# Routing in an MoE layer: expert numbers replaced by size as the order in which experts get their rows

## The chip, the cores and the metric

One NeuronCore of a Trainium2 chip runs the whole program. The metric is the device time of one launch in microseconds (us). The kernel before took 3481.39 us in the median of three runs (3467.72 to 3481.64).

## The reference, cut to what matters

One decoder layer for 2048 prompt tokens and 64 sample tokens (D = 1024, float32): attention and a chunked gating MLP, an output projection, then a mixture of 32 SwiGLU experts (four groups of eight; each token goes to one group and two experts of it), and a last RMSNorm. Attention and projections take the first two thirds of the time and are untouched here. What matters is this part of it:

```
def routed_experts(t, expert, gate, w_eg, w_eu, w_ed):     # t: 2112 tokens, expert: 2112 x 2
    order = jnp.argsort(flat_e)                            # assignments by expert
    counts = jnp.bincount(flat_e, length=N_EXPERTS)
    ...                                                    # each expert's rows padded to whole blocks
    yb = (silu(xblk @ w_eg[e]) * (xblk @ w_eu[e])) @ w_ed[e]   # w_eg, w_eu: 1024x512, w_ed: 512x1024
    return out.at[row_tok].add(yb * row_w)                 # each token sums its two experts' rows
```

Any placing of experts gives the same sums, so the order of the experts is free. With the reference's own inputs the 4224 assignments fall on experts 0 to 31 as 168, 164, 104, 402, 27, 61, 282, 144, 42, 42, 21, 69, 7, 14, 78, 59, 88, 64, 27, 714, 374, 165, 201, 113, 56, 7, 87, 55, 95, 44, 133, 317. In units of 64 rows, each expert rounded up, that is

```
3 3 2 7 1 1 5 3   1 1 1 2 1 1 2 1   2 1 1 12 6 3 4 2   1 1 2 1 2 1 3 5      sum 82
```

## The kernel before, in words

The program is a chain of stages; the last three are `routing`, `experts` and `combine`. Each stage is a `Block` in which every engine has its own instruction stream, and the stages don't overlap: the next begins when all engines have ended the one before. All orders are written out by hand, with semaphores between the engines.

`routing` (line 1479 on) turns the router's logits into tables. It is nearly all VectorE. `Chain.link` issues an instruction and makes VectorE wait for its completion before the next; `Chain.step` issues it without that wait. SyncE first loads four constants (L1561), `first` the last: a 32 x 32 table of ones where e' < e, broadcast to 128 partitions. VectorE and TensorE wait for all four. Then VectorE picks groups and experts, TensorE counts (L1576, L1577), and VectorE makes `nb`, the units of each expert (L1650). `start` (L1652) is the sum of the units of all lower-numbered experts, `end` is `start + nb` (L1653). The 82 units are cut into two streams: `half` is 41 (L1656), stream 0 has units 0 to 40 and stream 1 units 41 to 81. A block is 64 rows of a unit of stream 0 and 64 rows of a unit of stream 1; `uid` (L1659, L1660) holds the unit of each block in both streams. `be` is the expert of each such unit: the number of experts whose `end` is not above it (L1664, L1666), at most 31 (L1667). `fresh` is 1 where a block's expert in a stream is not the one of the block before (L1671), and in the first block. Blocks are worked in pairs, 21 pairs here, so 42 blocks, b0 to b41. In b41 stream 0 has unit 41 (which stream 1 works on in b0) and stream 1 unit 82, which is empty.
After that the destination row of each assignment is computed (L1677 to L1701), one-hot tables are made (L1704, L1710), and TensorE multiplies them (L1582) into `row_token`, the token of each row.

`experts` (line 1716 on) works through the blocks. `wg`, `wu` and `wd` in SBUF each hold one expert's 2 MB matrix per stream, with no second buffer. TensorE's order for block b is: 32 gate matmuls of b (L1855), 32 up matmuls of b (L1855), transposes of x of b+1 (L1848), 32 down matmuls of b-1 (L1883), transposes of h of b (L1871). SyncE's order for block b is `load_g(b)`, `load_u(b)`, `store_y(b-3)`, `load_d(b-1)`. `load` (L1789) looks at `fresh` for each stream: where it is 1 it issues a DMA of one 2 MB matrix, else it only increments the semaphore. Each load first waits until the matmuls that read the same buffer have ended:

```
def load_g(b):
    waited(sp, gate_done, b)      # all gates before b have ended
def load_u(b):
    waited(sp, up_done, b)
def load_d(b):
    waited(sp, y_done, b)         # all downs before b have ended
```

TensorE waits for both streams' weights before it begins the gate, up or down of a block. After the last pair `finish` issues `load_d(41)` and the last three stores. GpSimd gathers the rows of x for each block by indirect DMA, ScalarE and VectorE move results out of PSUM. `combine` gathers for each token its two rows of y from the scratch in HBM, adds them with their gates, adds the residual and normalises.

Of the kernel before, what the change touches and what calls it, by code (L numbers as in the profile page):

```python
# [22 lines left out]
ALU = mybir.AluOpType  # L23
ACT = mybir.ActivationFunctionType
AX = mybir.AxisListType
ds = bass.ds

P = 128
# [16 lines left out]
NE = NEG_G * EPG  # L45
# [9 lines left out]
NB = 2 * NPAIR  # L55
# [509 lines left out]
def constants():  # L565

    f = np.float32
# [8 lines left out]
    s = np.arange(ST)  # L576
# [11 lines left out]
    for b in range(DB):  # L588
# [4 lines left out]
    e = np.arange(NE)  # L593
# [10 lines left out]
        "c_mask_p": mask_p,  # L604
        "c_before": (t[:, None] < t[None, :]).astype(f),
        "c_iota": np.tile(np.arange(P, dtype=f), (P, 1)),
        "c_first": (e[None, :] < e[:, None]).astype(f).reshape(1, NE * NE),
        "c_tok": (np.arange(P)[:, None] + np.array([SEQ] + [P * i for i in range(NT)])[None, :]).astype(f),
    }

# [868 lines left out]
def routing(nc, io, mem, r):  # L1479
# [8 lines left out]
    with ExitStack() as ctx:  # L1488
        def sb(name, shape, dt=F32):
            return ctx.enter_context(nc.sbuf_tensor(name, shape, dt))  # L1490

        def sem(name):
            return ctx.enter_context(nc.semaphore(name))
# [5 lines left out]
        before = sb("before", [P, P])  # L1499
        ones = sb("ones", [P, P])  # L1500
        iota = sb("iota", [P, P])
        first = sb("first", [P, NE, NE])
        tok = sb("tok", [P, T])
        m1 = sb("rt_m1", [P, T])
        g_sum = sb("rt_gsum", [P, T])
# [13 lines left out]
        nb = sb("rt_nb", [P, NE])  # L1519
        cmp_b = sb("rt_cmp_b", [P, NE, MAXU])  # L1520
        cmp_f = sb("rt_cmp_f", [P, NE, NE])
        start = sb("rt_start", [P, NE])
        end = sb("rt_end", [P, NE])
# [11 lines left out]
        cmp_h = sb("rt_cmp_h", [P, NB])  # L1535
        uid = sb("rt_uid", [1, 2, NB])
        be = sb("rt_be", [1, 2, NB])
        fresh = sb("rt_fresh", [1, 2, NB])
        live = sb("rt_live", [1, NPAIR])
        cmp_e = sb("rt_cmp_e", [1, 2 * NB, NE])  # L1540
        ps = ctx.enter_context(nc.psum_tensor("rt_ps", [P, 4, 512], F32))
        ps_tok = ctx.enter_context(nc.psum_tensor("rt_ps_tok", [P, 512], F32))

        params_in = sem("rt_params_in")
# [11 lines left out]
        with nc.Block() as block:  # L1556
            @block.sync
            def _(sp):
                for dst, src in ((before, io["c_before"]), (iota, io["c_iota"]), (tok, io["c_tok"]),
                                 (first, io["c_first"].broadcast_to([P, NE * NE]).rearrange("p (a b) -> p a b", a=NE))):  # L1560
                    sp.dma_start(dst[:], src).then_inc(params_in, 16)  # L1561

            @block.scalar
# [6 lines left out]
            @block.tensor  # L1570
            def _(pe):
                pe.wait_ge(chosen, 1)
                pe.wait_ge(params_in, 64)
                flat = both[:].rearrange("p t e -> p (t e)")
                for n, w in enumerate((before, ones)):
                    pe.matmul(ps[:, 2 * n, 0:512], w[:], flat[:, 0:512], start=True, stop=True)  # L1576
                    last = pe.matmul(ps[:, 2 * n + 1, 0:T * NE - 512], w[:], flat[:, 512:T * NE], start=True, stop=True)  # L1577
                last.then_inc(counted, 1)
                for k in range(2):
                    pe.wait_ge(pair_ready, k + 1)  # L1580
                    for t in range(T):
                        last = pe.matmul(ps_tok[:, 0:NB], oh_row[:, k, t, :], oh_blk[:, k, t, :], start=(k == t == 0),  # L1582
                                         stop=(k == 1 and t == T - 1))
                last.then_inc(pair_done, 1)

            @block.vector
            def _(dve):
                v = nc.vector
                c = Chain(dve, own)
# [11 lines left out]
                    c.link(v.tensor_tensor(onehot, iota[:, 0:n].unsqueeze(1).to_broadcast([P, T, n]), spread(m1[:], n),  # L1601
                                           ALU.is_equal))

                dve.wait_ge(params_in, 64)
                c.link(v.memset(ones[:], 1.0))
                lgg = lg[:, :, 0:NEG_G]
                first_max(lgg, NEG_G, g_sum[:], cand_g[:], oh_g[:])
# [36 lines left out]
                for t in range(T):  # L1644
# [3 lines left out]
                c.link(v.tensor_tensor(cmp_b[:], nb[:].unsqueeze(2).to_broadcast([P, NE, MAXU]),  # L1648
                                       iota[:, 0:MAXU].unsqueeze(1).to_broadcast([P, NE, MAXU]), ALU.is_gt))
                c.link(v.tensor_reduce(nb[:], cmp_b[:], AX.X, ALU.add))  # L1650
                c.link(v.tensor_tensor(cmp_f[:], first[:], nb[:].unsqueeze(1).to_broadcast([P, NE, NE]), ALU.mult))
                c.link(v.tensor_reduce(start[:], cmp_f[:], AX.X, ALU.add))  # L1652
                c.link(v.tensor_tensor(end[:], start[:], nb[:], ALU.add))  # L1653

                c.link(v.tensor_tensor(cmp_h[:], iota[:, 0:2 * NB:2], end[:, NE - 1:NE].to_broadcast([P, NB]), ALU.is_lt))
                c.link(v.tensor_reduce(half[:], cmp_h[:], AX.X, ALU.add))  # L1656

                c.step(v.tensor_scalar(skip[:], half[:], -float(P), float(UNIT), ALU.mult, ALU.add))
# [2 lines left out]
                c.link(v.tensor_tensor(live[:], iota[0:1, 0:NB:2], half[0:1, :].to_broadcast([1, NPAIR]), ALU.is_lt))  # L1661
                c.link(v.tensor_reduce(m1[0:1, 0:1], live[:], AX.X, ALU.add))
                c.step(v.tensor_copy(r["pairs"][:], m1[0:1, 0:1]))
                c.link(v.tensor_tensor(cmp_e[:], uid[:].rearrange("p s b -> p (s b)").unsqueeze(2).to_broadcast([1, 2 * NB, NE]),  # L1664
                                       end[0:1, :].unsqueeze(1).to_broadcast([1, 2 * NB, NE]), ALU.is_ge))
                c.link(v.tensor_reduce(be[:].rearrange("p s b -> p (s b)"), cmp_e[:], AX.X, ALU.add))  # L1666
                c.link(v.tensor_scalar(be[:], be[:], float(NE - 1), None, ALU.min))  # L1667
                c.step(v.memset(r["unit_expert"][:], 0))
                c.step(v.memset(r["fresh"][:], 0))
                c.step(v.memset(fresh[:, :, 0:1], 1.0))  # L1670
                c.link(v.tensor_tensor(fresh[:, :, 1:NB], be[:, :, 1:NB], be[:, :, 0:NB - 1], ALU.is_gt))  # L1671
                for s in range(2):
                    at = slice(s * (NB + 2), s * (NB + 2) + NB)
                    c.step(v.tensor_copy(r["unit_expert"][:, at], be[:, s, :]))
# [593 lines left out]
```

## Time and profile before

| What | Value |
|---|---|
| median of three runs | 3481.39 us (3467.72 to 3481.64) |
| the profiled execution, its own time | 3463.04 us |
| its span in the trace | 3461.5 us, 1.5 us less |
| TensorE busy | 2957.7 us, 85% of the span |
| VectorE, ScalarE, GpSimd busy | 40%, 28%, 13% |
| first gate matmul of b0, last down matmuls | 2339.88 us, 3339.55 us |
| loads of w_exp_gate, w_exp_up, w_exp_down | 33 each, 2048 KB each |
| their median landing | 10.5, 11.8, 9.9 us |
| stores of y | 42, 512 KB each |

Times in the trace are microseconds from the start of the span. The chain of work that ended last, as the page follows it, covers only the last stage, since it is cut at the stages' boundaries; so the stages before are read from waits and from the order of time.

### The profile page before, as it was taken

To read this page: it belongs to the slowest core of one execution; us is meant where nothing else is said; L and a number is where in the kernel's file an instruction comes from. 1 tells how busy PE (TensorE), PEld (TensorE's weight loads), DVE (VectorE), ACT (ScalarE), POOL (GpSimd) and SP (SyncE) were. 2 spreads that over 40 slices of the span, in tenths; PEclk is the share of its full clock that TensorE was granted. 3 is DMA by queue.
4 is the path that set the end of the run, shared out by engine and by line. 5 is a ranking of instruction groups with operands and counts; after the bars stand their busy time and mean duration, and the time that the engine had idled before them with its cause. 6 is when DMAs were issued, how large, how long until landed. Compare 5 with 4: busy or idle time off the path is not lost. (4 is left out here: it accounts for less than half of the span.)

```text
span 3461.5 us, 54799 instructions
## 1 busy us (share of the span) xinstructions
PE 2957.7 (85%) x17860; PEld 1499.6 (43%) x17860; DVE 1378.3 (40%) x2706; ACT 971.3 (28%) x2216; POOL 443.0 (13%) x781
## 2 busy tenths in 40 slices
PE   5799999996798899999997899729999999889960
PEld 1244444444565566666655355423333333333320
DVE  2223322223666777877886445460000000000009
ACT  0122222223455566666654011100111111001114
POOL 0000000001332222222221000000000000000015
PEclk8899999997999999999999999859999999999985
DMA  9410110005998787786664653215452848999838
GB/s 346 155 37 36 45 45 36 36 30 198 323 334 285 273 281 253 254 268 216 230 211 147 192 172 133 78 57 185 156 179 97 303 155 303 400 375 343 307 141 336
DMA packets 278852, 688.24 MB, mean 199 GB/s; under 512 B 29056, under 2 KB 30336, under 8 KB 278520
## 3 DMA queue, kind: packets, MB, share of 16 engines
q1 hardware_dynamic: 208592, 456.18, 38.3%
q0 software_dynamic: 64528, 218.54, 17.6%
q10 hardware_dynamic: 5528, 11.02, 0.9%
q8 instruction: 102, 1.67, 0.2%
q14 instruction: 102, 0.84, 0.1%
HBM read 605.26 MB, written 80.37 MB: 198 GB/s over the span
## 5 line engine op out<-in xcount | busy, mean ns | idle before, releaser
L420 PE MATMUL z<-w_in_sb,hT 128*128 128x512 f32 (+1 forms) x1360 | 601.0, 602 | 0.7 <-ACT hT L455 0.7
L420 PEld LDWEIGHTS z<-w_in_sb,hT 128*128 128x128 f32 (+1 forms) x1360 | 254.8, 189 | 322.8 <-issue 320.4
L833 POOL DMA_DIRECT2D v_ring<-cache_v x512 | 276.2, 539 | 789.9 <-issue 788.1
L910 PE MATMUL ps_turned<-ident,k_ring 128*128 128x128 f32 x2048 | 300.4, 285 | 57.5 <-DMA k_ring<-cache_k 48.2
L1855 PE MATMUL e_gu<-wu,xT 128*64 128x512 f32 x1344 | 303.3, 605 | 20.4 <-DMA wu<-w_exp_up 20.4
L1855 PE MATMUL e_gu<-wg,xT 128*64 128x512 f32 x1344 | 301.4, 601 | 21.0 <-DMA wg<-w_exp_gate 20.3
L1883 PE MATMUL e_y<-wd,ehT 128*64 128x512 f32 x1344 | 299.4, 598 | 12.8 <-DMA wd<-w_exp_down 11.3
L910 PEld LDWEIGHTS ps_turned<-ident,k_ring 128*128 128x128 f32 x2048 | 229.6, 144 | 169.4 <-issue 87.8
L1008 ACT ACTIVATE kTs<-ps_turned 128x512 f32<-128x512 f32 x384 | 227.7, 599 | 205.3 <-PE ps_turned L910 204.7
L1926 DVE TENSOR_TENSOR hh<-e_gu,sg 128x512 f32<-128x512 f32 x42 | 29.0, 691 | 622.6 <-PE e_gu L1855 622.6
L1034 ACT ACTIVATE p_probs<-p_scores,neg_chunk_max 128x512 f32<-128x512 f32 (+3 forms) x320 | 196.5, 622 | 81.9 <-DVE neg_chunk_max L1151 81.2
L1855 PEld LDWEIGHTS e_gu<-wu,xT 128*64 128x64 f32 x1344 | 100.6, 140 | 217.2 <-issue 217.2
L1150 DVE TENSOR_REDUCE chunk_max<-p_scores 128x2 f32<-128x1024 f32 (+3 forms) x160 | 170.4, 1065 | 52.0 <-PE p_scores L948 49.7
L1855 PEld LDWEIGHTS e_gu<-wg,xT 128*64 128x64 f32 x1344 | 96.0, 138 | 197.1 <-issue 196.2
L1883 PEld LDWEIGHTS e_y<-wd,ehT 128*64 128x64 f32 x1344 | 95.6, 137 | 187.2 <-issue 185.4
L948 PE MATMUL p_scores<-kT,q_tile 64*128 64x512 f32 (+3 forms) x640 | 163.9, 589 | 10.9 <-ACT p_probs L1034 5.8
L1928 DVE COPY ehT<-e_h 128x512 f32<-128x512 f32 x42 | 29.0, 692 | 338.7 <-PE e_h L1871 338.7
L1900 ACT ACTIVATE xT<-e_x 128x1024 f32<-128x1024 f32 x43 | 44.0, 1023 | 409.2 <-PE e_x L1848 409.2
L936 PE MATMUL ps_o<-v_ring,pT 128*32 128x128 f32 x4096 | 139.2, 277 | 7.3 <-DVE pT L1112 7.3
L1347 PE MATMUL p_w<-w_out_sb,oaT 128*128 128x512 f32 (+1 forms) x272 | 128.9, 618 | 18.5 <-ACT oaT L1396 17.7
L919 PE MATMUL ps_s<-kTs,q_all 128*32 128x512 f32 x1024 | 138.8, 614 | 0.2 <-ACT probs L1015 0.2
L968 PE MATMUL p_o<-V,aT 128*128 128x128 f32 x1088 | 137.5, 282 | 0.6 <-ACT aT L1049 0.6
(302 smaller groups left out, 3347.0 us busy)
## 6 DMA issues: line engine op xcount, KB each, us to landing
v_ring<-cache_v POOLq DMA_DIRECT2D x512, 256.0 KB, 4.5
k_ring<-cache_k SPq DMA_DIRECT2D x512, 256.0 KB, 4.1
wg<-w_exp_gate SPq DMA_DIRECT2D x33, 2048.0 KB, 10.5
wu<-w_exp_up SPq DMA_DIRECT2D x33, 2048.0 KB, 11.8
wd<-w_exp_down SPq DMA_DIRECT2D x33, 2048.0 KB, 9.9
scratch_y<-y SPq DMA_DIRECT2D x42, 512.0 KB, 9.8
kT<-w_ada SPq DMA_DIRECT2D x6, 2048.0 KB, 16.1
V<-w_ada SPq DMA_DIRECT2D x6, 2048.0 KB, 16.2
```

The source lines that it names most:

```text
L420: last = pe.matmul(z[0:R, c, :], hT[:, k, 0:R], w[:, k, c * 512:(c + 1) * 512], start=(k == 0), stop=(k == KD - 1))
L833: eng.dma_start(ring[:, u, j, :], cache[0, ds(page, 1)].rearrange(layout)).then_inc(arrived[u], 16)
L910: last = pe.transpose(turned("turn_k", n, h)[:, j * P:(j + 1) * P], k_ring[:, n % K_RING, j, h * P:(h + 1) * P], ident[:])
L919: last = pe.matmul(ps_s[32 * h:32 * h + 32, :], q_all[:, n // STEPS, h, :], kTs[:, n % 2, h, :], start=True, stop=True, skip_group_check=True)
L936: last = pe.matmul(ps_o[32 * h:32 * h + 32, 0:DV], pT[:, n % 2, j, 32 * h:32 * h + 32], v_ring[:, n % V_RING, j, h * DV:(h + 1) * DV], sta ...
L948: last = pe.matmul(ps_c[:, m, 0:width(g, c)], q[rows, i % 2, h, :], kT[rows, h, c * CW:c * CW + width(g, c)], start=True, stop=True)
L968: last = pe.matmul(ps_v[:, 0:DV], aT[:, (n + c) % A_RING, j, :], V[:, 4 * c + j, h * DV:(h + 1) * DV], start=(c == 0 and j == 0), stop=(c ...
L1008: nc.scalar.activation(kTs[:, n % 2, h, :], turned("turn_k", n, h), ACT.Copy)\
L1034: nc.scalar.activation(p_probs[:, g % 2, m, c * CW:c * CW + width(g, c)], ps_c[:, m, 0:width(g, c)], ACT.Exp, bias=nm[:, g % 2, m, c:c + 1 ...
L1150: chain.link(v.tensor_reduce(p_mx[:, :, c], ps_c[:, :, 0:wd], AX.X, ALU.max))
L1855: last = pe.matmul(ps_gu[rows, n, :], xT[:, k, rows], w[:, s, k, :], start=(k == 0), stop=(k == KD - 1), skip_group_check=True)
L1883: last = pe.matmul(ps_y[rows, half, :], hT[:, k, rows], wd[:, s, k, half * 512:(half + 1) * 512], start=(k == 0), stop=(k == KF - 1), skip ...
```

## The change

The experts get their places by descending number of units, and by ascending number where units are equal. `key` is 32 times the units minus the expert's number; `start` becomes the sum of the units of all experts with a greater key. As experts no longer lie in the order of their numbers, a unit's expert can't be found by counting `end`s: for each unit and expert a 0 or 1 says whether start <= unit < end, this is multiplied by the expert's number and summed. The clamp to 31 is gone, `fresh` asks for another expert instead of a greater one, and the number of all units is summed directly. The table `first` and its load are gone.

```diff
--- before.py
+++ after.py
@@ -604,7 +604,6 @@
         "c_mask_p": mask_p,
         "c_before": (t[:, None] < t[None, :]).astype(f),
         "c_iota": np.tile(np.arange(P, dtype=f), (P, 1)),
-        "c_first": (e[None, :] < e[:, None]).astype(f).reshape(1, NE * NE),
         "c_tok": (np.arange(P)[:, None] + np.array([SEQ] + [P * i for i in range(NT)])[None, :]).astype(f),
     }
 
@@ -1499,7 +1498,6 @@
         before = sb("before", [P, P])
         ones = sb("ones", [P, P])
         iota = sb("iota", [P, P])
-        first = sb("first", [P, NE, NE])
         tok = sb("tok", [P, T])
         m1 = sb("rt_m1", [P, T])
         g_sum = sb("rt_gsum", [P, T])
@@ -1538,6 +1536,9 @@
         fresh = sb("rt_fresh", [1, 2, NB])
         live = sb("rt_live", [1, NPAIR])
         cmp_e = sb("rt_cmp_e", [1, 2 * NB, NE])
+        cmp_l = sb("rt_cmp_l", [1, 2 * NB, NE])
+        total = sb("rt_units", [P, 1])
+        key = sb("rt_key", [P, NE])
         ps = ctx.enter_context(nc.psum_tensor("rt_ps", [P, 4, 512], F32))
         ps_tok = ctx.enter_context(nc.psum_tensor("rt_ps_tok", [P, 512], F32))
 
@@ -1556,8 +1557,7 @@
         with nc.Block() as block:
             @block.sync
             def _(sp):
-                for dst, src in ((before, io["c_before"]), (iota, io["c_iota"]), (tok, io["c_tok"]),
-                                 (first, io["c_first"].broadcast_to([P, NE * NE]).rearrange("p (a b) -> p a b", a=NE))):
+                for dst, src in ((before, io["c_before"]), (iota, io["c_iota"]), (tok, io["c_tok"])):
                     sp.dma_start(dst[:], src).then_inc(params_in, 16)
 
             @block.scalar
@@ -1570,7 +1570,7 @@
             @block.tensor
             def _(pe):
                 pe.wait_ge(chosen, 1)
-                pe.wait_ge(params_in, 64)
+                pe.wait_ge(params_in, 48)
                 flat = both[:].rearrange("p t e -> p (t e)")
                 for n, w in enumerate((before, ones)):
                     pe.matmul(ps[:, 2 * n, 0:512], w[:], flat[:, 0:512], start=True, stop=True)
@@ -1601,7 +1601,7 @@
                     c.link(v.tensor_tensor(onehot, iota[:, 0:n].unsqueeze(1).to_broadcast([P, T, n]), spread(m1[:], n),
                                            ALU.is_equal))
 
-                dve.wait_ge(params_in, 64)
+                dve.wait_ge(params_in, 48)
                 c.link(v.memset(ones[:], 1.0))
                 lgg = lg[:, :, 0:NEG_G]
                 first_max(lgg, NEG_G, g_sum[:], cand_g[:], oh_g[:])
@@ -1648,11 +1648,16 @@
                 c.link(v.tensor_tensor(cmp_b[:], nb[:].unsqueeze(2).to_broadcast([P, NE, MAXU]),
                                        iota[:, 0:MAXU].unsqueeze(1).to_broadcast([P, NE, MAXU]), ALU.is_gt))
                 c.link(v.tensor_reduce(nb[:], cmp_b[:], AX.X, ALU.add))
-                c.link(v.tensor_tensor(cmp_f[:], first[:], nb[:].unsqueeze(1).to_broadcast([P, NE, NE]), ALU.mult))
+                c.step(v.tensor_reduce(total[:], nb[:], AX.X, ALU.add))
+                c.link(v.tensor_scalar(key[:], nb[:], float(NE), None, ALU.mult))
+                c.link(v.tensor_tensor(key[:], key[:], iota[:, 0:NE], ALU.subtract))
+                c.link(v.tensor_tensor(cmp_f[:], key[:].unsqueeze(1).to_broadcast([P, NE, NE]),
+                                       key[:].unsqueeze(2).to_broadcast([P, NE, NE]), ALU.is_gt))
+                c.link(v.tensor_tensor(cmp_f[:], cmp_f[:], nb[:].unsqueeze(1).to_broadcast([P, NE, NE]), ALU.mult))
                 c.link(v.tensor_reduce(start[:], cmp_f[:], AX.X, ALU.add))
                 c.link(v.tensor_tensor(end[:], start[:], nb[:], ALU.add))
 
-                c.link(v.tensor_tensor(cmp_h[:], iota[:, 0:2 * NB:2], end[:, NE - 1:NE].to_broadcast([P, NB]), ALU.is_lt))
+                c.link(v.tensor_tensor(cmp_h[:], iota[:, 0:2 * NB:2], total[:].to_broadcast([P, NB]), ALU.is_lt))
                 c.link(v.tensor_reduce(half[:], cmp_h[:], AX.X, ALU.add))
 
                 c.step(v.tensor_scalar(skip[:], half[:], -float(P), float(UNIT), ALU.mult, ALU.add))
@@ -1661,14 +1666,16 @@
                 c.link(v.tensor_tensor(live[:], iota[0:1, 0:NB:2], half[0:1, :].to_broadcast([1, NPAIR]), ALU.is_lt))
                 c.link(v.tensor_reduce(m1[0:1, 0:1], live[:], AX.X, ALU.add))
                 c.step(v.tensor_copy(r["pairs"][:], m1[0:1, 0:1]))
-                c.link(v.tensor_tensor(cmp_e[:], uid[:].rearrange("p s b -> p (s b)").unsqueeze(2).to_broadcast([1, 2 * NB, NE]),
-                                       end[0:1, :].unsqueeze(1).to_broadcast([1, 2 * NB, NE]), ALU.is_ge))
+                units = uid[:].rearrange("p s b -> p (s b)").unsqueeze(2).to_broadcast([1, 2 * NB, NE])
+                c.step(v.tensor_tensor(cmp_e[:], units, start[0:1, :].unsqueeze(1).to_broadcast([1, 2 * NB, NE]), ALU.is_ge))
+                c.link(v.tensor_tensor(cmp_l[:], units, end[0:1, :].unsqueeze(1).to_broadcast([1, 2 * NB, NE]), ALU.is_lt))
+                c.link(v.tensor_tensor(cmp_e[:], cmp_e[:], cmp_l[:], ALU.mult))
+                c.link(v.tensor_tensor(cmp_e[:], cmp_e[:], iota[0:1, 0:NE].unsqueeze(1).to_broadcast([1, 2 * NB, NE]), ALU.mult))
                 c.link(v.tensor_reduce(be[:].rearrange("p s b -> p (s b)"), cmp_e[:], AX.X, ALU.add))
-                c.link(v.tensor_scalar(be[:], be[:], float(NE - 1), None, ALU.min))
                 c.step(v.memset(r["unit_expert"][:], 0))
                 c.step(v.memset(r["fresh"][:], 0))
                 c.step(v.memset(fresh[:, :, 0:1], 1.0))
-                c.link(v.tensor_tensor(fresh[:, :, 1:NB], be[:, :, 1:NB], be[:, :, 0:NB - 1], ALU.is_gt))
+                c.link(v.tensor_tensor(fresh[:, :, 1:NB], be[:, :, 1:NB], be[:, :, 0:NB - 1], ALU.not_equal))
                 for s in range(2):
                     at = slice(s * (NB + 2), s * (NB + 2) + NB)
                     c.step(v.tensor_copy(r["unit_expert"][:, at], be[:, s, :]))
```

## Rows read from the trace of the kernel before

**Rows 1.** Waits, 2325 to 3345 us: who <- for whom: us, times, longest.

```profile
PE e_gu L1855 <- DMA wu<-w_exp_up: 20.4, 7, 3.7
PE e_gu L1855 <- DMA wg<-w_exp_gate: 20.3, 6, 8.2
PE e_y L1883 <- DMA wd<-w_exp_down: 11.3, 7, 3.5
```

**Rows 2.** TensorE timeline, gates b12, b13, b24, b29, b34, b41: start, duration.

```profile
2607.75 7.09 PE L1855 MATMUL e_gu<-wg,xT 128*64 128x512 f32 x32
...
2630.26 7.09 PE L1855 MATMUL e_gu<-wg,xT 128*64 128x512 f32 x32
...
2886.92 7.09 PE L1855 MATMUL e_gu<-wg,xT 128*64 128x512 f32 x32
...
3025.23 7.09 PE L1855 MATMUL e_gu<-wg,xT 128*64 128x512 f32 x32
...
3157.87 7.09 PE L1855 MATMUL e_gu<-wg,xT 128*64 128x512 f32 x32
...
3315.44 7.09 PE L1855 MATMUL e_gu<-wg,xT 128*64 128x512 f32 x32
```

**Rows 3.** TensorE's timeline, gate and up of b16; in brackets the idle time before.

```profile
2699.67 7.09 PE L1855 MATMUL e_gu<-wg,xT 128*64 128x512 f32 x32 [1.81 <-DMA wg<-w_exp_gate]
2710.48 8.78 PE L1855 MATMUL e_gu<-wu,xT 128*64 128x512 f32 x32 [3.72 <-DMA wu<-w_exp_up]
```

**Rows 4.** Windows; last three columns: granted clock, DMA share, GB/s.

```profile
3049.00:3078.00 29.00, 24.64 (x112) 9.19 (x114) 1.17 (x2) 2.61 (x3) 1.13 (x2) 0.94 1.01 373
3225.00:3248.00 23.00, 23.00 (x114) 8.31 (x115) 1.38 (x2) 3.13 (x4) 1.13 (x2) 1.00 0.95 328
```

**Rows 5.** SyncE's timeline: loads issued for b0 (down), b36 and b37 (gate).

```profile
2360.93 2.38 SPq L1789 DMA_DIRECT2D wd<-w_exp_down  x2
...
3190.04 0.38 SPq L1789 DMA_DIRECT2D wg<-w_exp_gate  x1
...
3211.58 0.38 SPq L1789 DMA_DIRECT2D wg<-w_exp_gate  x1
```

**Rows 6.** TensorE's timeline: up of b0, up of b1, down of b0.

```profile
2350.68 7.09 PE L1855 MATMUL e_gu<-wu,xT 128*64 128x512 f32 x32 [2.21 <-DMA wu<-w_exp_up]
...
2366.82 7.04 PE L1855 MATMUL e_gu<-wu,xT 128*64 128x512 f32 x32
...
2375.04 7.09 PE L1883 MATMUL e_y<-wd,ehT 128*64 128x512 f32 x32 [0.15 <-DMA wd<-w_exp_down]
```

**Rows 7.** TensorE's timeline at the end: downs of b40 and b41.

```profile
3330.35 7.09 PE L1883 MATMUL e_y<-wd,ehT 128*64 128x512 f32 x32
...
3339.55 7.09 PE L1883 MATMUL e_y<-wd,ehT 128*64 128x512 f32 x32 [1.52 <-SPq L1791]
```

**Rows 8.** DMA issues from 3291 to 3312 us: KB each, us to landing.

```profile
wd<-w_exp_down SPq DMA_DIRECT2D x1, 2048.0 KB, 7.8
```

**Rows 9.** TensorE's timeline at the end of routing.

```profile
2304.37 14.75 PE L1582 MATMUL rt_ps_tok<-rt_oh_blk,rt_oh_row 128*128 128x50 f32 x68 [41.27 <-DVE rt_oh_blk L1710]
```

**Rows 10.** VectorE's timeline: its first instruction of routing.

```profile
2243.61 0.17 DVE L1605 MEMSET ones<- 128x128 f32 x1 [5.15 <-DMA first<-c_first]
```

**Rows 11.** SyncE's timeline: the issue of the third constant.

```profile
2239.59 0.42 SPq L1561 DMA_DIRECT2D tok<-c_tok  x1
```

**Rows 12.** The tile tok: its landing.

```profile
DMA to landing us min/median/max: 1.9/1.9/1.9
```

**Rows 13.** VectorE's timeline in routing.

```profile
2268.48 0.18 DVE L1647 TENSOR_SCALAR rt_nb<-rt_off 128x32 f32<-128x32 f32 x1
...
2271.28 1.23 DVE L1651 TENSOR_TENSOR rt_cmp_f<-first,rt_nb 128x1024 f32<-128x1024 f32 x1
...
2275.26 3.47 DVE L1664 TENSOR_TENSOR rt_cmp_e<-rt_uid,rt_end 1x3200 f32<-1x3200 f32 x1
...
2282.27 0.20 DVE L1667 TENSOR_SCALAR rt_be<-rt_be 1x100 f32<-1x100 f32 x1
```

## The prediction, made before the changed kernel was run

> **What bounds the kernel now.** Read first the page's shares by engine, then the waits between the end of routing and the end of the expert stage, then TensorE's timeline of that stage, and last the SP queue's issues and landings. The reader is to see that TensorE is the bound of the expert stage and that what it loses there are waits for weights: 20.4 us for up weights, 20.3 for gate weights (8.2 of them at the start) and 11.3 for down weights [rows 1]. Without such a wait a block takes 22.51 us from one gate to the next (2630.26 - 2607.75) [rows 2]. Blocks are numbered b0 to b41 here. From the gate of b12 (2607.75) to that of b41 (3315.44) are 707.69 us, and 29 x 22.51 = 652.8, so weights cost 54.9 us there [rows 2].
>
> Where? A block can need new weights in one stream ("single", 3 loads of 2 MB), in both ("double", 6 loads) or in neither. The list of units (in the section on the reference) puts the new experts of stream 0 at b0, 3, 6, 8, 15, 16, 17, 22, 25 to 28, 30, 31, 32, 34, 35, 37, 38, 39, and of stream 1 at b0, 10, 16, 19, 23, 25, 26, 27, 29, 30, 32, 33, 36: 33 loads of each kind, as many as the profile's table has. Doubles after b0 are b16, 25, 26, 27, 30, 32. All stalls lie around these. From b24's gate (2886.92) to b29's (3025.23): 138.31 - 5 x 22.51 = 25.8 us for three doubles. b29 to b34 (3157.87): 132.64 - 112.55 = 20.1 us for two. The rest, 54.9 - 25.8 - 20.1 = 9.0 us, is b16 alone [rows 2]. Singles cost nothing: b34 to b41 keep the pitch exactly (157.57 / 7) [rows 2], though b34 to b39 each need new weights and the DMA engines are 0.95 busy with them, against 1.01 at 373 GB/s around the double b30 [rows 4].
>
> **What the change does to the loads.** Sorted by units the experts have 12, 7, 6, 5, 5, 4, five times 3, seven times 2, fourteen times 1; 82 units, so half is still 41 and the blocks still 42. Stream 0 is new at b0, 12, 19, 25, 30, 35, 39. Stream 1 starts with the last unit of a 3-unit expert and is new at b0, 1, 4, 7, 10, then 13, 15, 17, 19, 21, 23, 25, then b27 to b40 each. Unit 82, which nobody owns (stream 1 of b41), used to be clamped to expert 31, the expert already loaded; now no interval holds it, the sum gives expert 0, `not_equal` calls it fresh, and a load of weights that nobody needs follows. That is 34 loads of each kind. Doubles after b0: b19, 25, 30, 35, 39: five instead of six, never next to each other.
>
> **Term 1, doubles.** b16 is the pattern of an isolated double: its gate waits 1.81, its up 3.72 and takes 8.78 [rows 3] where an undisturbed up takes 7.09 [rows 6], and the rest, 1.8, falls to its down weights; 9.0 us in all. b30, 35 and 39 lie among singles: between the 9.0 of b16 and the 10.0 of the pair; I take 9.3 each, 27.9. b19 and b25 have no load in the next block, so their down weights compete with less: between 1.81 + 3.72 + 1.69 = 7.2 (b16 without its down wait) and 9.0; I take 8.0, 16.0 in both. Sum 43.9 (between 3 x 9.0 + 14.4 = 41.4 and 3 x 10.0 + 18 = 48). Against 54.9 that is -11.0 (between -13.5 and -7).
>
> **Term 2, b1.** b1 used to need nothing. Its single comes in the one place without a down stage between two blocks' work. Stream 1's load is issued 2.6 us after its release (by the pitch the gate of b35 ends at 3157.87 + 22.51 + 7.09 = 3187.47, the load for b36 goes out at 3190.04), stream 0's 1.6 (3209.98 and 3211.58) [rows 2, 5]. b0's up ends at 2357.8 (2350.68 + 7.09) [rows 6], so b1's up weights are asked for at 2360.4 and land 8 to 10 us later (7.8 is the landing of one alone [rows 8]), at 2368.4 to 2370.4, where up started at 2366.82 [rows 6]: 1.5 to 3.5 us. Queued behind them are b0's two down loads, which now took from 2360.93 [rows 5] to 2374.9, where down started on them [rows 6]: 2 MB more at the 373 GB/s of the busiest stretch [rows 4] are 5.6 us, minus the earlier start of 0.5: down starts about 5.1 us late, which contains the wait before it. +5 (between +3 and +7; b1's gate weights, asked for at about 2351 and wanted at 2359.9, may add a part of one).
>
> **Term 3, the end.** The last down weights can only be asked for when b40's down has ended, at 3330.35 + 7.09 = 3337.44, since the buffer is shared. Now the last down starts at 3339.55, after SP has merely counted [rows 7]. After the change SP issues a load at 3337.4 + 2.6 = 3340.0; alone on the DMA engines such a load takes 7.8 us [rows 8], so the last down starts at 3347.8: +8.3. TensorE has then idled for about 10 us, and 32 matmuls after a shorter gap took 8.78 [rows 3] instead of 7.09: +1.5. Behind this load on SP's queue stand the stores of y of b39 and b40, and ScalarE's copy of b41 waits for the first; issued at about 3341 they are done before the last down ends. Nothing hides the load itself, since the store of y and the whole last stage follow: +9.8 (between +8, no slower matmuls, and +11.5). The Trainium skill, page "DMA: Bandwidth & Descriptors", section "Anatomy of one DMA", fits a transfer as about 2.0 us fixed plus its bytes at 436 GB/s; by that a load of 2 MB is an estimated 6.8 us, and the sum would be 1.0 us less. The row, 7.8 us, is longer than the rule and decides.
>
> **Term 4, routing.** It is one chain of VectorE instructions while TensorE waits (41.27 us before the token matmuls) [rows 9], so each added instruction counts in full. Three more passes over 1x3200 elements (`is_lt`, two `mult`): by the row of the same shape 3.47 each, with about 0.03 to the next 3.50: 10.5. One `is_gt` over 128x1024: 1.23 + 0.04. Key, multiply and subtract: 0.18 + 0.04 each; total of units: some 0.1, as it isn't waited for. Away: the clamp, 0.2 and its gap, and 0.1 because the first compare isn't waited for: 0.35 [rows 13]. Sum 10.5 + 1.27 + 0.44 + 0.1 - 0.35 = +12.0 (between 11.5 and 12.5; the replaced multiply and the `not_equal` cost as before). The load of `first` goes: VectorE started at 2243.61 with its landing; now the last to land is `tok`, issued at 2239.59 and there after 1.9 us, 2241.5 [rows 10 to 12]: -2.1 (between -2.1 and -0.5, should something else be late). Term 4 is +9.9.
>
> Moved rows: y lands in other places of the scratch, and the last stage gathers by row as before: 0, within 1 us either way.
>
> **Sum.** -11.0 + 5 + 9.8 + 9.9 = +13.7 us. The profiled execution took 3463.04 us, so 3476.7 by its measure. The median of the three runs shown, 3481.39, is 18.4 us above that execution and one of them is near it; on the median the forecast is 3481.39 + 13.7 = 3495.1, say 3495 us, +0.39%. Differences under 0.5% (17.4 us) I call no change.
>
> **The rivals.**
> *Faster.* One mechanism: a double costs so much today only because of its neighbours (b25 to 27 in a row, b30 and b32 with b31 between). Outside the doubles the change adds 24.7 us; so it is faster as soon as five doubles cost under 54.9 - 24.7 = 30.2 us, 6.0 each. For it: the DMA engines stood at 1.01 around b30 [rows 4], and b18, 20, 24, 26 will be without loads. Against it: b16, with no load in b11 to b14 and none in b18, cost 9.0, and its gate and up terms alone are 7.2. At 3 us each the time would be 3481.4 + 24.7 - 39.9 = 3466. Chance 0.07.
> *The long single run chokes.* From b27 to b41 each block loads, all in stream 1, whose issues come about 1 us later than stream 0's [rows 5]. If a double's backlog never drains and each of the fifteen blocks waits about 1 us, it is +28, 3510. For it: 0.95 of the DMA engines in a single block [rows 4]. Against it: b34 to b39 keep the pitch, b36 among them a stream-1 load. Chance 0.15.
> *One of the new costs is not there.* b1's or the last block's load is hidden, or the measured routing makes no such load. Without the tail it is +3.9, 3485; without b1 +8.7, 3490. The change would still not pay. For it: the counts must be exact to the unit for both. Against it: the 33 loads and every stall fall where the list puts them. Chance 0.10.
> *The forecast*, +8 to +20: 0.68.
>
> **How the numbers follow.** Adding the ends of the terms gives from +6 (-13.5 + 3 + 8 + 9.4 - 1) to +24.5 (-7 + 7 + 11.5 + 12 + 1). The runs themselves lie up to 14 us apart (3467.72 to 3481.64), so a median can come out as low as 3463 + 14 = 3477. Range 3476 to 3507, which leaves out the faster rival and the worst of the choking one. Slower by over 0.5%: a quarter of the forecast's 0.68 and nearly all of the choking 0.15: 0.31. Faster by over 0.5%: most of the 0.07, 0.05. Within: 0.64.
>
> **What would show each step.** Term 1: the gate pitch of 22.51 from b2 to b18, stalls only around b19, 25, 30, 35, 39, about 9 us each; wrong if singles in b27 to b41 stall. Term 2: down of b0 about 5 us late after b0's gate. Term 3: the last down starting about 10 us after b40's down, on the landing of w_exp_down, as a 34th load. Term 4: three passes of 3.47 us, and VectorE starting on `tok`. The prediction is wrong if the stretch from b3's gate to b41's is not some 11 us shorter, or if the routing chain is longer by anything far from 10 us.

## The result

The changed kernel takes 3498.36 us in the median of seven runs (3491.34 to 3504.61), the kernel before 3481.64 (3467.72 to 3485.73). The ratio is 1.0061 with a 95% interval of 1.0043 to 1.0078: slower by 0.6%, some 21 us (the two medians lie 16.7 us apart). The forecast was 3495 us, +0.39%. Of the three outcomes to which the prediction gave chances, the measured ratio falls under "slower by over 0.5%" (0.31) and not under the likeliest, "within 0.5%" (0.64); its interval begins at 0.43%, so the two can't be told apart with certainty.

The spans of the two profiled executions, 3461.5 and 3496.8 us, differ by 35.3 us, and 14.65 of these lie ahead of the last router logits, in code that is the same in both. Two more profiles of the kernel before (e9, e12 below) show how much that part moves by itself: the last logits began to be written at 2238.3 us in the first profile and at 2262.4 and 2248.4 us in these. So the comparison begins at the last logits:

| Piece, us | before | changed | difference | forecast |
|---|---|---|---|---|
| last logits to VectorE's start of routing | 5.34 | 3.33 | -2.0 | -2.1 |
| start of routing to `row_token` | 75.56 | 87.50 | +11.9 | +12.0 |
| `row_token` to gate of b0 | 20.71 | 21.27 | +0.6 | 0 |
| gate of b0 to gate of b3 | 65.27 | 70.13 | +4.9 | +5 |
| gate of b3 to gate of b41 | 910.29 | 904.55 | -5.7 | -11.0 |
| gate of b41 to end of last down | 31.20 | 43.30 | +12.1 | +9.8 |
| last stage | 114.86 | 113.80 | -1.1 | 0 |
| sum | 1223.23 | 1243.88 | +20.7 | +13.7 |

The profile after. First the waits of the expert stage, against [rows 1] (who waits <- for whom: total us, times, longest). There is one gate wait more, as many up waits, and two fewer down waits, of which one is 11.2 us long:

```profile
PE e_gu L1862 <- DMA wg<-w_exp_gate: 23.2, 7, 8.4
PE e_y L1890 <- DMA wd<-w_exp_down: 17.6, 5, 11.2
PE e_gu L1862 <- DMA wu<-w_exp_up: 17.6, 7, 3.7
```

VectorE's timeline in routing, against [rows 10, 13] (start us, duration). It begins on `tok`, and the passes over 1x3200 elements stand in a row, 3.51 us apart:

```profile
2256.25 0.17 DVE L1605 MEMSET ones<- 128x128 f32 x1 [3.13 <-DMA tok<-c_tok]
...
2284.42 1.22 DVE L1654 TENSOR_TENSOR rt_cmp_f<-rt_key 128x1024 f32<-128x1024 f32 x1
...
2293.06 3.47 DVE L1671 TENSOR_TENSOR rt_cmp_l<-rt_uid,rt_end 1x3200 f32<-1x3200 f32 x1
2296.57 3.48 DVE L1672 TENSOR_TENSOR rt_cmp_e<-rt_cmp_e,rt_cmp_l 1x3200 f32<-1x3200 f32 x1
2300.08 3.48 DVE L1673 TENSOR_TENSOR rt_cmp_e<-rt_cmp_e,iota 1x3200 f32<-1x3200 f32 x1
```

TensorE at the start of the stage, b1's gate and up and b0's down, against [rows 6]. b1 waits twice for its new weights, and its up then runs 8.79 us:

```profile
2385.53 7.09 PE L1862 MATMUL e_gu<-wg,xT 128*64 128x512 f32 x32 [1.35 <-DMA wg<-w_exp_gate]
2394.83 8.79 PE L1862 MATMUL e_gu<-wu,xT 128*64 128x512 f32 x32 [2.22 <-DMA wu<-w_exp_up]
...
2405.03 7.09 PE L1890 MATMUL e_y<-wd,ehT 128*64 128x512 f32 x32 [0.39 <-DMA wd<-w_exp_down]
```

TensorE around two doubles, against [rows 3]: b19's gate and up, alone among free blocks (the next gate follows at 2824.98 and then the pitch holds), and b30's gate, up and down inside the run of singles:

```profile
2796.81 7.09 PE L1862 MATMUL e_gu<-wg,xT 128*64 128x512 f32 x32 [1.41 <-DMA wg<-w_exp_gate]
2807.63 8.78 PE L1862 MATMUL e_gu<-wu,xT 128*64 128x512 f32 x32 [3.74 <-DMA wu<-w_exp_up]
...
3061.71 8.41 PE L1862 MATMUL e_gu<-wg,xT 128*64 128x512 f32 x32 [3.44 <-DMA wg<-w_exp_gate]
3072.49 7.09 PE L1862 MATMUL e_gu<-wu,xT 128*64 128x512 f32 x32 [2.38 <-DMA wu<-w_exp_up]
...
3105.07 8.78 PE L1890 MATMUL e_y<-wd,ehT 128*64 128x512 f32 x32 [1.96 <-DMA wd<-w_exp_down]
```

Gates of b3 and b41, against [rows 2]; the difference is 904.55:

```profile
2435.15 7.09 PE L1862 MATMUL e_gu<-wg,xT 128*64 128x512 f32 x32
...
3339.70 7.09 PE L1862 MATMUL e_gu<-wg,xT 128*64 128x512 f32 x32
```

The end, against [rows 7]: downs of b40 and b41. The load between them goes out on SP at 3364.24, 2.5 us after the first has ended, and the second waits for it. The third line is that load among the DMA issues from 3360 to 3380 us (KB, us from issue to landing), against [rows 8]:

```profile
3354.61 7.09 PE L1890 MATMUL e_y<-wd,ehT 128*64 128x512 f32 x32
...
3373.47 9.53 PE L1890 MATMUL e_y<-wd,ehT 128*64 128x512 f32 x32 [11.19 <-DMA wd<-w_exp_down]
...
wd<-w_exp_down SPq DMA_DIRECT2D x1, 2048.0 KB, 9.0
```

### The profile page after: what moved, and what is told of

The parts are those of the page before. It is cut to its first block and busy times, and to the rows that moved or that the text cites. A ratio compares the mean times of both kernels' runs of the same rounds, so it can differ in the third digit from the quotient of the medians.

```text
span 3496.8 us, 54824 instructions
## 1 busy us (share of the span) xinstructions
PE 2973.5 (85%) x17860; PEld 1503.4 (43%) x17860; DVE 1389.9 (40%) x2712; ACT 973.2 (28%) x2216; POOL 443.7 (13%) x781
## 3 DMA queue, kind: packets, MB, share of 16 engines
q0 software_dynamic: 64528, 218.54, 17.4%
## 6 DMA issues: line engine op xcount, KB each, us to landing
scratch_y<-y SPq DMA_DIRECT2D x42, 512.0 KB, 10.4
```

## The experiments

All pieces below, in us, are those of the table above. Where the text says what a double cost, it is what it added to the pitch of 22.51 us, summed over the gates that it delayed. The pieces are from one profiled execution of each kernel; the ratios are from all of its runs and also contain what the stages ahead of routing varied by.

| Kernel | ratio to before, 95% | start of routing to `row_token` | b0 to b3 | b3 to b41 | b41 to end |
|---|---|---|---|---|---|
| before (first profile) | 1 | 75.56 | 65.27 | 910.29 | 31.20 |
| e9, e12: before again | one run each | 75.53, 75.53 | 65.73, 65.17 | 907.82, 916.10 | 31.19, 31.19 |
| changed (first profile) | 1.0061 (1.0043 to 1.0078) | 87.50 | 70.13 | 904.55 | 43.30 |
| e10: changed again | one run | 87.52 | 70.36 | 905.45 | 43.14 |
| e1: changed, old order | 1.0065 (1.0040 to 1.0090) | 87.51 | 65.59 | 917.72 | 43.08 |
| e2: changed, no tail load | 1.0030 (1.0007 to 1.0052) | 87.98 | 70.40 | 904.80 | 31.18 |
| e3: changed, no load for b1 | 1.0037 (1.0016 to 1.0058) | 87.65 | 64.99 | 905.89 | 43.73 |
| e4: changed, stream 1 issued first | 1.0034 (1.0018 to 1.0051) | 87.52 | 70.11 | 898.57 | 42.58 |
| e5: before, experts found late | 0.9971 (0.9948 to 0.9994) | 67.36 | 65.12 | 917.92 | 31.19 |
| e6: changed, experts found late | 1.0021 (0.9999 to 1.0043) | 77.10 | 70.49 | 905.46 | 43.29 |
| e7: stream 1 ascending | 0.9883 (0.9841 to 0.9925) | 88.46 | 70.17 | 868.84 | 31.19 |
| e8: all that helped | 0.9839 (0.9793 to 0.9885) | 71.04 | 69.47 | 867.56 | 31.08 |
| e11: before, stream 1 issued first | 0.9999 (0.9986 to 1.0011) | 75.53 | 65.11 | 917.83 | 31.08 |

**e1: the new instructions with the old order.**

```diff
-                c.link(v.tensor_scalar(key[:], nb[:], float(NE), None, ALU.mult))
+                c.link(v.tensor_scalar(key[:], nb[:], 0.0, None, ALU.mult))
```

> The changed kernel with a key that ignores the units (0 x units - number): all its new instructions, but the experts lie in the order of their numbers as before, so the loads of b0 to b40 are those of before; the empty unit of b41 still asks for expert 0. My ledger (routing +9.9, order -5.7 and b1 +4.9, tail +12.1): against the kernel before, routing +9.9, first gate to gate of b3 65.3 us as before, gate of b3 to gate of b41 910.3 as before, from there to the end of the last down 43 instead of 31; in all +22, nothing gained over the changed kernel. Rival: the order itself is what makes the changed kernel slower (a long single run that chokes): then this is clearly faster than the changed kernel, by 8 us or more.

Every piece came as expected but one: b3 to b41 took 917.7, not 910.3, though the loads are those of before. Since the old order costs no less than the new one, the rival falls: the order is not what slows the changed kernel. Against the changed kernel, which has the same instructions and the same load at b41, the old order costs 13.2 us more from b3 to b41 and 4.5 us less at the start, which is what the new order is worth. That the same loads cost 7 us more than in the first profile led to e9 and e12.

**e2: no load for the empty unit.**

```diff
+                c.step(v.tensor_tensor(owned[:], uid[:], total[0:1, :].unsqueeze(1).to_broadcast([1, 2, NB]), ALU.is_lt))
                 c.link(v.tensor_tensor(fresh[:, :, 1:NB], be[:, :, 1:NB], be[:, :, 0:NB - 1], ALU.not_equal))
+                c.link(v.tensor_tensor(fresh[:], fresh[:], owned[:], ALU.mult))
```

> The changed kernel with fresh set to 0 for units that no expert owns (one compare and one multiply on 1x100 more, 0.5 us), so b41 loads nothing. Theory (the load of the last down weights is fully exposed): gate of b41 to end of last down 31.2 us instead of 43.3, so 12 us less there, 11.6 in all, and 33 loads. Rival (the end waits for the stores of y or the slower matmuls anyway): under 5 us less.

TensorE's last down of e2. It again waits only for SP's count, and 12.1 us are gone from the piece; the pieces ahead of it stay, but for the 0.5 us of the two added instructions, and the last stage took 118.0 us instead of 113.8 (see the end):

```profile
3369.79 7.09 PE L1893 MATMUL e_y<-wd,ehT 128*64 128x512 f32 x32 [1.51 <-SPq L1801]
```

**e3: no load for b1** (half of the rows of b1 to b3 are computed with the weights of another expert).

```diff
+                c.link(v.memset(fresh[:, 1:2, 1:2], 0.0))
```

> The changed kernel without the load of stream 1 for b1 (fresh set to 0 there, so that half block is computed with the wrong weights until b4). Theory: first gate to gate of b3 65.3 us instead of 70.1, the rest as in the changed kernel. Rival (the start of the stage is slower for another reason, such as the order of gathers): 70 stays.

5.1 us went from that piece alone. The same three instructions as above, with no wait for weights left:

```profile
2387.88 7.09 PE L1863 MATMUL e_gu<-wg,xT 128*64 128x512 f32 x32 [0.68 <-ACT xT L1908]
2394.80 7.04 PE L1863 MATMUL e_gu<-wu,xT 128*64 128x512 f32 x32
...
2402.92 7.09 PE L1891 MATMUL e_y<-wd,ehT 128*64 128x512 f32 x32
```

**e4: the other stream's loads first.**

```diff
-                    for s in range(2):
+                    for s in (1, 0):
                         at = ds(b + s * (NB + 2), 1)
```

> The changed kernel with the two streams' loads issued in the other order (stream 1 first), nothing else. In the changed kernel the doubles among singles cost 11.2, 10.2 and 12.5 us, those alone 7.1 and 8.1. Theory A (stream 1's loads go out about 1 us later than stream 0's, and in the single run all are stream 1's): the three fall to about 9 each, b1's term from 4.9 to about 4, the last load by 1 us. Theory B (the single run itself fills the DMA engines, and a double comes on top of loads still under way): the three stay at 10 to 12.5, and only the start and the end gain 1 us each.

The doubles b30, b35 and b39 cost 9.5, 9.2 and 9.0, 27.6 together. In the five profiles of the changed kernel's order with stream 0 first (changed, e2, e3, e6, e10) the three cost 33.9, 34.4, 33.3, 34.1 and 36.8 together. The two alone, b19 and b25, stayed (15.5 against 13.3 to 17.2). The last piece fell by 0.7 us, to 42.58. That speaks for theory A; it rests on one profile of e4, and the gain of 1 us at b1 did not come. The ratios of e4 and of the changed kernel (1.0034 and 1.0061) point the same way, but their intervals just overlap. b30 there, its gate, its up, and its down:

```profile
3070.74 9.91 PE L1862 MATMUL e_gu<-wg,xT 128*64 128x512 f32 x32 [3.82 <-DMA wg<-w_exp_gate]
3081.52 7.09 PE L1862 MATMUL e_gu<-wu,xT 128*64 128x512 f32 x32 [0.87 <-DMA wu<-w_exp_up]
...
3113.78 7.09 PE L1890 MATMUL e_y<-wd,ehT 128*64 128x512 f32 x32 [1.64 <-issue]
```

**e11: the same swap on the kernel before**, to tell "stream 1 first is better" from "the stream with the long run first".

> The kernel before with stream 1's loads issued first. Theory A (what helps the changed kernel's long single run is that its single loads, all of stream 1, go out 1 us earlier): in the old order most single loads are stream 0's, which now go out 1 us later, so nothing is gained: 910 to 920 us from gate of b3 to gate of b41. Rival (the order (1, 0) is better by itself): 905 or less.

917.8 us in one profile and a ratio of 0.9999 over ten runs: nothing gained. So the order (1, 0) is not better by itself; with e4 this fits the theory that the swap helps where the run of singles is stream 1's.

**e5 and e6: the expert of each unit found late.** The passes from `be` to `fresh` stand directly ahead of VectorE's wait for the token matmuls; a copy of `start` is kept for them in e6.

```diff
-                c.link(v.tensor_tensor(cmp_e[:], uid[:].rearrange("p s b -> p (s b)").unsqueeze(2).to_broadcast([1, 2 * NB, NE]),
-                                       end[0:1, :].unsqueeze(1).to_broadcast([1, 2 * NB, NE]), ALU.is_ge))
-                c.link(v.tensor_reduce(be[:].rearrange("p s b -> p (s b)"), cmp_e[:], AX.X, ALU.add))
...
+                c.link(v.tensor_tensor(cmp_e[:], uid[:].rearrange("p s b -> p (s b)").unsqueeze(2).to_broadcast([1, 2 * NB, NE]),
+                                       end[0:1, :].unsqueeze(1).to_broadcast([1, 2 * NB, NE]), ALU.is_ge))
...
                 dve.wait_ge(pair_done, 1)
```

> The kernel before, with the expert-of-each-unit passes (7.6 us of VectorE) moved behind the one-hot tables, into the 10.5 us in which VectorE waits for the token matmuls. Loads and order are those of before, so this is also a second look at the stalls of that order. Theory (what fits into the wait is free): first routing instruction to row_token 75.6 - 7.6 = 68 us. Rival (the passes delay row_token all the same): 75 stays. The stalls from gate of b3 to gate of b41 were 54.9 us in one execution of this order and 62.3 in another (e1_old_order); if they vary by themselves, this one lies between or near: 908 to 920.

> The changed kernel with its five passes over 1x3200 elements (17.9 us with what follows them) moved behind the one-hot tables, into the wait of 10.5 us. Theory: 10.4 us are hidden, 7.5 remain: first routing instruction to row_token 87.5 - 10.4 = 77 us, the rest as in the changed kernel. If each added instruction were already partly hidden, it would gain less than the full 10.4.

8.2 us (7.6 expected) and 10.4 us (10.4) less to `row_token`. VectorE's timeline in e6: the passes now fill the wait, and what sticks out, some 8 us, is still paid. In e5 everything fits, and 2.31 us of waiting are left:

```profile
2319.37 3.47 DVE L1706 TENSOR_TENSOR rt_cmp_e<-rt_uid,rt_start 1x3200 f32<-1x3200 f32 x1
...
2333.31 3.47 DVE L1710 TENSOR_REDUCE rt_be<-rt_cmp_e 1x100 f32<-1x3200 f32 x1
...
2337.96 0.20 DVE L1722 COPY row_token<-rt_ps_tok 128x50 f32<-128x50 f32 x1
```

```profile
2323.83 0.21 DVE L1714 COPY row_token<-rt_ps_tok 128x50 f32<-128x50 f32 x1 [2.31 <-PE rt_ps_tok L1582]
```

**e7: stream 1 walked backwards.** `last` is 2 x half - 1; the row in y follows from the block.

```diff
-  c.step(v.tensor_tensor(uid[:, 1, :], iota[0:1, 0:NB], half[0:1, :].to_broadcast([1, NB]), ALU.add))
+  c.step(v.tensor_tensor(uid[:, 1, :], last[0:1, :].to_broadcast([1, NB]), iota[0:1, 0:NB], ALU.subtract))
...
+  c.link(v.tensor_scalar(blk[:, k, :], unit[:, k, :], -2.0, None, ALU.mult))
+  c.link(v.tensor_tensor(blk[:, k, :], blk[:, k, :], last[:].to_broadcast([P, T]), ALU.add))
+  c.link(v.tensor_tensor(blk[:, k, :], blk[:, k, :], late[:, k, :], ALU.mult))
+  c.link(v.tensor_tensor(blk[:, k, :], unit[:, k, :], blk[:, k, :], ALU.add))
+  c.link(v.scalar_tensor_tensor(out=dest[k][:], in0=blk[:, k, :], scalar=float(P), in1=row[:, k, :], op0=ALU.mult, op1=ALU.add))
```

> The changed kernel with stream 1 walked backwards: block b takes unit 2 x half - 1 - b, so the small experts meet the 12-unit expert of stream 0, and their loads fall at b0 to b13, 14, 16, 18, 20, 22, 24, 26, 28, 31, 34, 37, 40; stream 0's stay at b0, 12, 19, 25, 30, 35, 39. One double (b12) is left, and b41 takes the expert that b40 had, so nothing is loaded there. Theory (the stalls are doubles, 9 to 12 us each among singles, and nothing else): gate of b3 to gate of b41 855.4 + 11 = 866 us instead of 904.6, end 31.2 instead of 43.3, routing about +0.8 for three more short instructions per expert choice: about 50 us less than the changed kernel, 29 less than before. Rival (singles in a long run cost by themselves): b3 to b12 would stall too, and the gain is under 40.

35.7 us less than the changed kernel from b3 to b41, 12.1 at the end, 46.5 from the logits on, where about 50 were expected. Against the kernel before it is 27 us less from the logits on (1197.3 against 1224.4 in the mean of three profiles), where 29 were expected; the ratio of all runs, 0.9883, would be 41 us, with an interval from 26 to 55. All that is left of stalls is b12's 13.4 us (11 expected). b12's gate and up, b12's down, and the last down:

```profile
2645.58 10.02 PE L1862 MATMUL e_gu<-wg,xT 128*64 128x512 f32 x32 [3.37 <-DMA wg<-w_exp_gate]
2656.37 7.09 PE L1862 MATMUL e_gu<-wu,xT 128*64 128x512 f32 x32 [0.77 <-DMA wu<-w_exp_up]
...
2690.15 9.92 PE L1890 MATMUL e_y<-wd,ehT 128*64 128x512 f32 x32 [3.16 <-DMA wd<-w_exp_down]
...
3332.49 7.09 PE L1890 MATMUL e_y<-wd,ehT 128*64 128x512 f32 x32 [1.51 <-SPq L1798]
```

b3 to b11 need new weights in every block and keep the pitch from b3's gate to b11's: singles in a row are free there, which the rival denied.

**e8: the version to keep.** e7, e4's order of issue, and the expert of each unit found with the units on the 128 partitions, turned into a row by two small matmuls:

```diff
+  c.step(v.tensor_tensor(in_e[:], ucol[:].to_broadcast([P, 2, NE]), start[:].unsqueeze(1).to_broadcast([P, 2, NE]), ALU.is_ge))
+  c.link(v.tensor_tensor(in_l[:], ucol[:].to_broadcast([P, 2, NE]), end[:].unsqueeze(1).to_broadcast([P, 2, NE]), ALU.is_lt))
...
+  v.tensor_reduce(be_col[:], in_e[:], AX.X, ALU.add).then_inc(be_ready, 1)
...
+  last = pe.matmul(ps[0:1, 0, s * NB:(s + 1) * NB], be_col[:, s:s + 1], mem["ident"][:, 0:NB], start=True, stop=True)
```

> The ascending stream 1, stream 1's loads issued first, and the expert of each unit worked out with the units on the partitions (four passes over 128x64 and one reduction, then two small matmuls that turn the column into a row, read back during VectorE's wait). Theory: routing 87.5 - 17.5 + 1.5 + 0.8 = 72 us, first gate to gate of b3 70, gate of b3 to gate of b41 855.4 + 9.5 = 865, end 31.2: some 66 us less than the changed kernel, 45 less than before, ratio 0.987. If the loads gain nothing and only routing does: ratio 1.001.

3431.52 us in the median (3419.42 to 3434.49, 4 runs), faster than the kernel before by 1.6% (interval 1.2% to 2.1%), where 1.3% was expected. From the logits on it took 1177.8 us, 46.6 less than the kernel before in the mean of three profiles, where 45 was expected. The routing took 71.0 us (72 expected), b3 to b41 867.6 (865). Two of the five instructions that stand in place of five of 3.47 us each:

```profile
2288.55 0.23 DVE L1675 TENSOR_TENSOR rt_in_e<-rt_ucol,rt_start 128x64 f32<-128x64 f32 x1
2288.69 0.22 DVE L1676 TENSOR_TENSOR rt_in_l<-rt_ucol,rt_end 128x64 f32<-128x64 f32 x1
```

**e9, e12 and e10: both kernels again, unchanged.**

> The kernel before, unchanged, profiled once more. Gate of b3 to gate of b41 was 910.3 us in the first profiled execution; the two variants with the same loads in the same order took 917.7 and 917.9. If the stalls of one program vary between executions: 910 to 919 here. If the first was typical and the variants differ by their routing code: 910 within 1.

> The kernel before, unchanged, a third profile, for how much its stalls vary: see e9_before_again.

> The changed kernel, unchanged, profiled once more. Four executions with its order and its loads up to b41 took 904.6, 904.8, 905.9 and 905.5 us from gate of b3 to gate of b41. Expected 904 to 906.5, and 43.3 from the gate of b41 to the end of the last down.

The stalls of one and the same program vary: the kernel before took 907.8, 910.3 and 916.1 us from b3 to b41, the new order 904.6 to 905.9 in five profiles. e1, e5 and e11, which have the loads of the old order there but other instructions, took 917.7 to 917.9; 916.1 in an unchanged kernel makes it likely that this is the same variation, but that their other code adds a little is not excluded. A part of the difference, 2.3 us of 8.3 between e9 and e12, can be seen at b16's down, worked on in b17's turn: it waits 1.84 us in e9 and 2.40 in e12, and in e12 it then runs 8.78 instead of 7.09:

```profile
2767.55 7.09 PE L1883 MATMUL e_y<-wd,ehT 128*64 128x512 f32 x32 [1.84 <-DMA wd<-w_exp_down]
```

```profile
2755.81 8.78 PE L1883 MATMUL e_y<-wd,ehT 128*64 128x512 f32 x32 [2.40 <-DMA wd<-w_exp_down]
```

## Why the prediction was right, and where it was off

The mechanism was right in each of its four terms, and none of the rivals came. Two terms were mis-sized, both so that the change came out slower than forecast: the gain of the doubles was 5.7 us instead of 11.0, and the end cost 12.1 instead of 9.8. By its own sign, "wrong if the stretch from b3's gate to b41's is not some 11 us shorter", the prediction missed this stretch in the first pair of profiles.

- **What the change does to the loads.** Right to the block: 34 loads of each kind, stalls around b19, 25, 30, 35, 39 and b1, pitch of 22.51 everywhere else between b2 and b41.
- **Term 1, doubles: -11.0 forecast, -5.7 in the first two profiles,** -6.4 between the means of the two kernels' own profiles (three, 911.4, and two, 905.0); over all six profiles with the loads of the old order (e11 with the other order of issue among them) and the five with the new it is -9.4 (914.6 and 905.2). So it lies between the forecast and a little past its outer bound (-7). The part that was mis-sized is the doubles among singles: 9.3 each were taken, from b16 and from the pair; the five profiles of the new order have 11.5 in the mean, single ones from 8.4 to 13.6. The step that failed is that one profile gave the size. b16, which cost 9.0 there, cost 7.9, 11.7, 12.4 and 13.4 in the four other profiles of this order with stream 0 issued first (e9, e12, e1, e5), 10.9 in the mean of the five, nearly the 11.5. The whole stretch from b3 to b41 had 54.9 us of stalls in the profile that the forecast was made from, and 59.2 in the mean of all six. So the forecast's number for the doubles was a low draw; how much the long run of stream 1's singles adds to it is open, beyond e4's one profile, in which the three cost 9.2 each. The two alone were right: 8.0 forecast, 7.7 in the mean.
- **Term 2, b1: +5 forecast, +4.9.** Shown by e3, which takes 5.1 back. The path was the forecast's too: b0's down, 4.9 us late after b0's gate, was released by its own second load of weights, issued at 2389.0 behind b1's and landed 15.9 us after its issue. On TensorE b1's gate waited 0.7 us longer than before and b1's up 2.22, and the up took 1.7 longer; these fill nearly the same time. In e4 the same down waited for no load any more and started no earlier.
- **Term 3, the end: +9.8 forecast, +12.1.** Shown by e2. The load landed 9.0 us after its issue, and the down started at 9.2, where 7.8 was taken from a load that ran alone, and the down took 9.53 where 8.6 was taken. That two stores of y are issued right behind this load may be why it is slower than the 7.8; it was not tried. The fit of the Trainium skill ("DMA: Bandwidth & Descriptors", section "Anatomy of one DMA — SWDGE (gpsimd) path") is for loads issued from GpSimd, while this one is issued from SyncE; the estimate by it, 6.8 us, was further off, and the measured 9.0 decides.
- **Term 4, routing: +9.9 forecast, +9.9.** The row of the same shape, 3.47 us, gave the duration of the new passes to 0.01 us. That this chain counts in full was shown by e5 and e6: passes taken out of it and put into VectorE's wait of 10.5 us for the token matmuls took 8.2 and 10.4 us from the time to `row_token`.
- **Rivals.** "A double is dear only because of its neighbours": b19, with no load in the blocks before and after, cost 7.1. "The long single run chokes": in the changed kernel b26 to b29, b32 to b34 and b37 to b38 keep the pitch from gate to gate, and so do nine singles in a row in e7. "One of the new costs is not there": both were, and e2 and e3 take them away one by one.
- **The verdict.** The means of three and two profiles from the logits on (1224.4 and 1244.4) differ by 20.0 us, and the ratio says some 21; both are just above the 17.4 us that were called the bound, and the forecast of 13.7 lay below it. The 7 us between forecast and trace (13.7 and 20.7) are the two mis-sized terms, 5.3 and 2.3, less half a microsecond in pieces that were put at nothing. That the total still lay in the range is no luck of errors that cancel, since both point the same way, but the range was wide.

The change gains what it was built on, but too little: it leaves five doubles of six, since the large experts of stream 0 change most often just where stream 1 works on one-unit experts. In e7 the same two lists run against each other, and one double is left.

## What to carry to other kernels

Count coincidences, not loads: with single-buffered weights, new weights in one stream, away from a double, cost nothing from b3 to b40, and in both streams of a single block they cost 6 to 15 us over all profiles; e7 removes all but one of these with 33 loads of each kind, as many as the kernel before. At the two ends, where no full block of matmuls lies over the load, even one stream's cost 5 and 12 us. Look at what a rewritten formula gives for the empty case (a clamp gone, one useless load, 12 us at the very end where nothing hides it). And spread small table arithmetic over the partitions: the same five operations took 3.47 us each with 3200 elements on one partition and 0.22 with 64 on each of 128.

## What the runs showed that was not expected

- A wait of about 2 us can cost 1.7 us more than itself, or nothing. Over the 14 profiles, the 32 matmuls of a gate, up or down took 7.09 us after each of 68 waits from 0.9 to under 1.95 us, and 8.59 us or more after each of 31 waits over 3.73 us. After the 132 waits between these they took 7.09 us in 44 cases and more, mostly 8.78, in 88; both are in the lines above (7.09 after 2.38 and 8.79 after 2.22, in one profile). The granted clock was 0.81 from 3105 to 3114 us, around b30's down in the changed kernel (8.78 us), and 1.00 from 3115 to 3121, so a part of that down ran at the lower of the two levels, 1.2 GHz instead of 2.4. The length of the wait alone does not decide which it is; what else does isn't shown.
- The order in which SP issues two streams' loads was worth 6.7 us of 905 where one stream has the long run of singles, in the one profile of e4, and nothing in the old order (e11).
- The last stage took 113.4 to 114.9 us in twelve profiles and 118.0 and 117.3 in e2 and e4; why stays open.
- From b3 to b41 three executions of the unchanged kernel before differ by 8 us (907.8 to 916.1), while the five profiles with the new order lie within 1.4.
